# Ten weight buffers for the experts of a mixture layer: four gate and up pairs and two down buffers in place of three sets of three

**Profile.** The page is one execution under the profiler, slowest core; times in us unless marked ns, Lnnn a source line. Parts: engine busy times, 40 slices in busy tenths (PEclk is TensorE's granted clock), DMA queues, the critical chain, the costliest instruction groups (busy, mean ns, idle before and its releaser), DMA issues.

```text
span 699.0 us, 7951 instructions
## 1 busy us (share of the span) xinstructions
PE 603.2 (86%) x3056; PEld 471.3 (67%) x3056; DVE 521.7 (75%) x667; ACT 329.1 (47%) x445; POOL 142.7 (20%) x101
## 2 busy tenths in 40 slices
PE   0879999999999979999999999943999999999820
PEld 0269778889887656556678888833788887778510
DVE  1573599999999876998964420699999978888077
ACT  5143124241103655566655221363588777777242
POOL 0002000005995000000232342011132312213400
PEclk9989999999999989999999999985999999999975
DMA  7972955555102100000334500088799999997173
GB/s 281 412 269 92 356 181 181 181 188 197 44 1 86 61 1 0 1 0 1 121 120 156 186 1 1 0 319 307 306 386 407 387 352 369 371 349 293 38 301 150
DMA packets 42028, 130.26 MB, mean 186 GB/s; under 512 B 9728, under 2 KB 18532, under 8 KB 32392
## 3 DMA queue, kind: packets, MB, share of 16 engines
q1 hardware_dynamic: 33816, 117.30, 44.3%
q0 software_dynamic: 5760, 11.55, 4.4%
q10 hardware_dynamic: 2416, 0.92, 0.5%
HBM read 126.96 MB, written 14.32 MB: 202 GB/s over the span
## 4 chain that ended last, share of the span: by engine, by line
PE 46%; DVE 30%; DMA 17%; issue 3%; ACT 2%; SPq 1%; POOL 1%; ACTq 0%; DVEq 0%; POOLq 0%
DMA m_raw<-in_moe_w_down_dram 10%; DVE cy L1532 10%; PE ps L575 8%; PE ps L577 8%; PE ps L576 8%; DMA raw<-in_w_ada_dram 4%; PE ps L739 2%; PE ps L895 2%; PE ps L897 2%; PE ps L896 2%; DVE w_lo L1490 2%; PE ps L557 2%; DVE dn L1674 1%; DVE ss_qk L1647 1%; PE ps L867 1%
## 5 line engine op out<-in xcount | busy, mean ns | idle before, releaser
L1532 DVE SCALAR_TENSOR_TENSOR cy<-cu,tapw,cy 128x655 f32<-128x655 f32 x120 | 114.7, 956 | 3.5
L1952 DVE TENSOR_TENSOR gu_lo<-m_raw,gu_hi 128x2048 fp32r<-128x2048 f32 x34 | 77.7, 2288 | 4.7 <-ACT gu_hi L1240 3.1
L1240 ACT ACTIVATE gu_hi<-m_raw 128x2048 fp32r<-128x2048 f32 x34 | 65.2, 1919 | 18.1 <-DMA m_raw<-in_moe_w_gate_dram 9.4
L1390 POOL TENSOR_TENSOR w_lo<-raw,w_hi 128x2048 fp32r<-128x2048 f32 x7 | 32.7, 4678 | 164.2 <-ACT w_hi L1169 164.2
L575 PE MATMUL ps<-w_hi,mix 128*128 128x512 f32 x140 | 54.9, 392 | 0.0
L577 PE MATMUL ps<-w_hi,mix 128*128 128x512 f32 x140 | 54.5, 390 | 0.0
L576 PE MATMUL ps<-w_lo,mix 128*128 128x512 f32 x140 | 54.5, 389 | 0.0
L895 PE MATMUL ps<-gu_hi,xt_h 128*128 128x512 f32 x128 | 51.4, 402 | 0.0
L897 PE MATMUL ps<-gu_hi,xt_l 128*128 128x512 f32 x128 | 50.1, 391 | 0.0
L896 PE MATMUL ps<-gu_lo,xt_h 128*128 128x512 f32 x128 | 49.8, 389 | 0.0
L615 PE MATMUL ps<-hT,w_hi 128*128 128x320 f32 x160 | 48.7, 312 | 0.0
(11 more groups left out here) (377 smaller groups left out, 1455.5 us busy)
## 6 DMA issues: line engine op xcount, KB each, us to landing
raw<-in_w_ada_dram SPq DMA_DIRECT2D x24, 1024.0 KB, 7.7
m_raw<-in_moe_w_gate_dram SPq DMA_DIRECT2D x17, 1024.0 KB, 10.0
m_raw<-in_moe_w_up_dram SPq DMA_DIRECT2D x17, 1024.0 KB, 13.1
m_raw<-in_moe_w_down_dram SPq DMA_DIRECT2D x16, 1024.0 KB, 15.1
raw<-in_w_in_dram SPq DMA_DIRECT2D x11, 1024.0 KB, 7.1
raw<-in_w_out_dram SPq DMA_DIRECT2D x8, 1024.0 KB, 5.3
h_rows<-h2k SPq DMA_DIRECT2D x5, 512.0 KB, 11.7
ya<-y_rows SPq DMA_DIRECT2D x5, 512.0 KB, 7.0
```

Source lines behind the costliest of these rows:

```text
L1240: act.activation(gu_hi[q][:, :, u * FF:(u + 1) * FF], m_raw[3 * s + u][:, :].rearrange("p (k n) -> p k n", k=KB), ACT.Copy).then_inc((g_hi ...
L1532: ins = dve.scalar_tensor_tensor(out=cy[:, blk, :], in0=cu[:, blk, i:i + CY], scalar=w, in1=cy[:, blk, :], op0=MUL, op1=ADD)
L1952: dve.tensor_tensor(gu_lo[s][:, u, :, :], m_raw[3 * s + u][:, :].rearrange("p (k n) -> p k n", k=KB), gu_hi[q][:, :, u * FF:(u + 1) * FF]. ...
```

**Timings so far.**

| what | value |
|---|---|
| median of 3 runs | 699.84 us (698.92 to 701.35) |
| the profiled execution: time, span | 701.13 us, 699.0 us |
| busy over the span: TensorE, VectorE, ScalarE | 86%, 75%, 47% |
| 520 to 540 us: TensorE busy, DMA share, rate | 20.00 us, 1.01, 414 GB/s |
| 580 to 600 us: TensorE busy, DMA share, rate | 18.47 us, 0.93, 361 GB/s |
| transfer of a down chunk in the chain that ended last | 10% of the span |
| one subtraction of a gate or up chunk (L1952), one copy (L1240) | 2288 ns, 1919 ns |
| granted TensorE clock, mean | 0.953 |

**Reference program.**

```python
D_MODEL = 1024; N_EXPERTS = 16; EXPERT_FF = 256        # 512 sample + 128 prompt tokens, float32
hid = silu(einsum('td,edf->tef', x, moe_w_gate)) * einsum('td,edf->tef', x, moe_w_up)
out = einsum('tef,efd->td', hid * gates[:, :, None], moe_w_down)
x = x + g2 * out                                       # then a final RMS norm
```

**Patch.** The nine chunk buffers in three sets become ten: eight in four pairs for gate and up, two for down. The tenth lies in a region that small tables use before, so the second expert's down chunk waits for the router's logits. A down chunk is asked for ahead of the pair of the same turn. ScalarE copies the down chunk of expert i in turn i behind the tokens' copy, ahead of the second copy of the pair (before: that of i+1, at the end of turn i, and two ahead of the loop). VectorE makes its lower part last in turn i (before: second), and the up chunk's lower part of i+1 in turn i (before: of i+2, last). The vectors `g2t` are loaded when the down product of the last expert is done, and the squares of the final norm go to PSUM.

```diff
+PAIRS, DOWNS = 4, 2
-    M_SLOT = [R1 + 8192 * n for n in range(5)] + [R2 + 8192 * n for n in range(4)]
+    M_SLOT = [R1 + 8192 * n for n in range(4)] + [R2 + 8192 * n for n in range(4)] + [R1 + 32768, L]
...
+        sp.wait_ge(lg_ps, 3)
         load_weights(sp, 1, 1, 2)
         sp.wait_ge(xg_in[0], 16)
-        for m in range(3):
-            load_weights(sp, 2, 2, m)
-
-        for i in range(NE + 2 - SETS):
+        for i in range(2, PAIRS):
+            load_weights(sp, i, i, 0)
+            load_weights(sp, i, i, 1)
+
+        for i in range(NE):
...
-            if i + SETS <= NE:
-                sp.wait_ge(hid_made[raw_set(i)], set_count(i))
-                load_weights(sp, i + SETS if i + SETS < NE else first_e, raw_set(i), 0)
-                load_weights(sp, i + SETS if i + SETS < NE else first_e, raw_set(i), 1)
-            if i >= 1 and i - 1 + SETS < NE:
+            if i >= 1 and i - 1 + DOWNS < NE:
                 sp.wait_ge(dn_ps, i)
-                load_weights(sp, i - 1 + SETS, raw_set(i - 1), 2)
+                load_weights(sp, i - 1 + DOWNS if i - 1 + DOWNS < NE else first_e, i - 1 + DOWNS, 2)
+            if i + PAIRS <= NE:
+                sp.wait_ge(hid_made[gu_set(i)], gu_count(i))
+                load_weights(sp, i + PAIRS if i + PAIRS < NE else first_e, i + PAIRS, 0)
+                load_weights(sp, i + PAIRS if i + PAIRS < NE else first_e, i + PAIRS, 1)
+        sp.wait_ge(dn_ps, NE)
         for cnd in range(2):
             sp.dma_start(g2t[:, cnd, :], row[cnd, 3].partition_broadcast(P)).then_inc(g1_in, 16)
...
         act.wait_ge(lg_ps, 2)
-        down_hi(0)
...
-        down_hi(1)
...
             hidden_hi(i)
             if i + 2 <= NE:
                 tokens_hi(i + 2)
+            down_hi(i)
+            if i + 2 <= NE:
                 gate_up_hi(i + 2, 1)
-            if i >= 1 and i + 1 < NE:
-                down_hi(i + 1)
...
-            act.activation(ysq[t % 2][:, :], x[:, t, :], ACT.Square, accum_out=ss[:, t:t + 1]).then_inc(sq_made, 1)
+            act.activation(pair(2 + t % 2, D), x[:, t, :], ACT.Square, accum_out=ss[:, t:t + 1]).then_inc(sq_made, 1)
...
-        pool.wait_ge(dn_ps, NE - SETS + 1)
+        pool.wait_ge(dn_ps, NE - DOWNS + 1)
...
         gate_up_lo(1, 0)
-        gate_up_lo(1, 1)
         for i in range(NE):
...
             hidden(i)
             if i == 0:
                 late_lists()
-            down_lo(i)
+            gate_up_lo(i + 1, 1)
             if i + 2 <= NE:
                 gate_up_lo(i + 2, 0)
             hidden_lo(i)
             if i + 2 <= NE:
                 tokens_lo(i + 2)
-                gate_up_lo(i + 2, 1)
+            down_lo(i)
```

More of the change, by code:

```diff
@@ L58 @@
 N_LIST1 = NTILE + 2 - NE + NTILE + 2
-SETS = 3
+PAIRS, DOWNS = 4, 2
 def build(nc, x_prompt, x_sample, cache_k, cache_v, c, c_ctx, w_ada, b_ada, norm_mix, norm_ffn, w_in, w_out,
@@ L190, in build @@
     ovf = rsmall("ovf", [N_OV])
-    M_SLOT = [R1 + 8192 * n for n in range(5)] + [R2 + 8192 * n for n in range(4)]
+    M_SLOT = [R1 + 8192 * n for n in range(4)] + [R2 + 8192 * n for n in range(4)] + [R1 + 32768, L]
     m_raw = [at(f"m_raw{n}", [CHUNK], o) for n, o in enumerate(M_SLOT)]
[L194 to L198, removed]
+    gu_lo = [at(f"gu_lo{s}", [2, KB, FF], M_SLOT[2 * s], f32r) for s in range(PAIRS)]
+    assert all(M_SLOT[2 * s + 1] == M_SLOT[2 * s] + 8192 for s in range(PAIRS))
+    gu_raw = at("gu_raw", [2, KB, FF], M_SLOT[2 * (NE % PAIRS)])
+    d_raw = at("d_raw", [2, D], M_SLOT[2 * PAIRS + NE % DOWNS])
+    d_lo = [at(f"d_lo{s}", [2, D], M_SLOT[s], f32r) for s in (2 * PAIRS, 2 * PAIRS + 1)]
     gu_hi = [at(f"gu_hi{q}", [KB, 2 * FF], R, f32r) for q, R in enumerate((RAW, HL))]
@@ L214, in build @@
     ht_f = at("ht_f", [2, P], L + 30720)
-    Y_SLOT = [M_SLOT[n] for n in (0, 1, 2, 6, 7)]
+    Y_SLOT = [M_SLOT[n] for n in (2, 3, 5, 6, 7)]
     ya = [at(f"ya{t}", [D], Y_SLOT[t]) for t in range(TT)]
     yb = [at(f"yb{t}", [D], Y_SLOT[t] + 4096) for t in range(TT)]
-    ysq = [at(f"ysq{s}", [D], M_SLOT[8] + 4096 * s) for s in range(2)]
     ident, ones = small("ident", [P]), small("ones", [P])
@@ L279, in build @@
         "gsub_made gexp_made A_made rank_ps gates_made hot_made idx_ps idx_made np_made iota_in xg_clear next_gu_in next_d_in")
-    m_in = [sem(f"m_in{n}") for n in range(3 * SETS)]
-    hid_made = [sem(f"hid_made{s}") for s in range(SETS)]
+    m_in = [sem(f"m_in{n}") for n in range(2 * PAIRS + DOWNS)]
+    hid_made = [sem(f"hid_made{s}") for s in range(PAIRS)]
     xg_in = [sem(f"xg_in{q}") for q in range(2)]
@@ L343, in mixrow, with gu_set, gu_count, d_set @@
         return mix1[:, k] if k < 4 else mix2[:, k] if k < 8 else mix2[:, k - 8] if k < 12 else mix1[:, k - 8]
-    def raw_set(i):
-        return i % SETS if isinstance(i, int) else NE % SETS
+    def gu_set(i):
+        return i % PAIRS if isinstance(i, int) else NE % PAIRS
+    def gu_count(i):
+        return i // PAIRS + 1 if isinstance(i, int) else i - (NE - NE // PAIRS - 1)
+    def d_set(i):
+        return i % DOWNS if isinstance(i, int) else NE % DOWNS
+    def d_count(i):
+        return i // DOWNS + 1 if isinstance(i, int) else i - (NE - NE // DOWNS - 1)
     def hi_set(i):
@@ L355, in xt_set, with load_weights @@
         return i % 2 if isinstance(i, int) else 0
-    def set_count(i):
-        return i // SETS + 1 if isinstance(i, int) else i - (NE - NE // SETS - 1)
-    def load_weights(eng, e, q, m):
+    def load_weights(eng, e, i, m):
         at_e = slice(e, e + 1) if isinstance(e, int) else bass.ds(e, 1)
         src = (w_g, w_u, w_d)[m][:, at_e, :, :].rearrange("p a k n -> p (a k) n")
-        eng.dma_start(m_raw[3 * q + m][:, :].rearrange("p (k n) -> p k n", k=KB if m < 2 else 2), src).then_inc(m_in[3 * q + m], 16)
+        n = 2 * gu_set(i) + m if m < 2 else 2 * PAIRS + d_set(i)
+        eng.dma_start(m_raw[n][:, :].rearrange("p (k n) -> p k n", k=KB if m < 2 else 2), src).then_inc(m_in[n], 16)
     UNITS = HEADS + KV
@@ L492, in _ @@
             store_rows(t)
+        sp.wait_ge(lg_ps, 3)
         load_weights(sp, 1, 1, 2)
         sp.wait_ge(xg_in[0], 16)
-        for m in range(3):
-            load_weights(sp, 2, 2, m)
-        for i in range(NE + 2 - SETS):
-            if i + SETS == NE:
+        for i in range(2, PAIRS):
+            load_weights(sp, i, i, 0)
+            load_weights(sp, i, i, 1)
+        for i in range(NE):
+            if i + PAIRS == NE:
                 sp.wait_ge(np_made, 1)
@@ L870, in gate_up @@
         def gate_up(i):
-            q, s = hi_set(i), raw_set(i)
+            q, s = hi_set(i), gu_set(i)
             out = bank(2 + q)
@@ L900, in hidden_T @@
         def hidden_T(i):
-            pe.wait_ge(hid_made[raw_set(i)], set_count(i))
+            pe.wait_ge(hid_made[gu_set(i)], gu_count(i))
             if not isinstance(i, int):
@@ L921, in down @@
                 return
-            q, s = hi_set(i), raw_set(i)
+            q, s = hi_set(i), d_set(i)
             pe.wait_ge(ht_lo, i + 1)
@@ L1236, in gate_up_hi @@
         def gate_up_hi(i, u):
-            q, s = hi_set(i), raw_set(i)
-            act.wait_ge(m_in[3 * s + u], 16 * set_count(i))
-            act.activation(gu_hi[q][:, :, u * FF:(u + 1) * FF], m_raw[3 * s + u][:, :].rearrange("p (k n) -> p k n", k=KB),
+            q, n = hi_set(i), 2 * gu_set(i) + u
+            act.wait_ge(m_in[n], 16 * gu_count(i))
+            act.activation(gu_hi[q][:, :, u * FF:(u + 1) * FF], m_raw[n][:, :].rearrange("p (k n) -> p k n", k=KB),
                            ACT.Copy).then_inc((g_hi, u_hi)[u], 1)
         def down_hi(i):
-            q, s = hi_set(i), raw_set(i)
-            act.wait_ge(m_in[3 * s + 2], 16 * set_count(i))
-            act.activation(d_hi[q][:, :, :].rearrange("p f n -> p (f n)"), m_raw[3 * s + 2][:, :], ACT.Copy).then_inc(dh_made, 1)
+            q, n = hi_set(i), 2 * PAIRS + d_set(i)
+            act.wait_ge(m_in[n], 16 * d_count(i))
+            act.activation(d_hi[q][:, :, :].rearrange("p f n -> p (f n)"), m_raw[n][:, :], ACT.Copy).then_inc(dh_made, 1)
         gate_up_hi(0, 0)
@@ L1430, in _ @@
         with pool.Fori(0, extra) as r:
-            pool.wait_ge(hid_made[NE % SETS], r + (NE // SETS + 1))
+            pool.wait_ge(hid_made[NE % PAIRS], r + (NE // PAIRS + 1))
             pool.wait_ge(next_d_in, r * 16 + 16)
@@ L1948, in gate_up_lo @@
         def gate_up_lo(i, u):
-            q, s = hi_set(i), raw_set(i)
+            q, s = hi_set(i), gu_set(i)
             dve.wait_ge((g_hi, u_hi)[u], i + 1)
-            dve.tensor_tensor(gu_lo[s][:, u, :, :], m_raw[3 * s + u][:, :].rearrange("p (k n) -> p k n", k=KB),
+            dve.tensor_tensor(gu_lo[s][:, u, :, :], m_raw[2 * s + u][:, :].rearrange("p (k n) -> p k n", k=KB),
                               gu_hi[q][:, :, u * FF:(u + 1) * FF].bitcast(f32), SUB).then_inc(gu_split, 1)
@@ L1962, in hidden @@
             dve.wait_ge(sg_made, i + 1)
```

(6 more changed lines are left out.)

**Estimate beforehand.** It took the expert tiles to be bound by engine work at 9.34 us, later by waits for down weights, and after the change by a 9.53 us loop: 699.8 + 2.1 (start) - 2.5 (tiles) = 699.4 us, range 696.8 to 702.6.

**Effect.** The edit hardly moved the run time (+0.45%).

| | before | changed |
|---|---|---|
| median of 15 runs each, us | 701.36 (698.6 to 704.12) | 705.03 (701.21 to 708.25) |
| ratio to before, 95% interval | 1 | 1.0045 (1.0026 to 1.0063) |
| span of the profiled execution, us | 699.0 | 703.5 |
| transfers of down chunks in the chain that ended last | 10% of the span | not among its listed lines |
| median request to landing, down chunk / up chunk, us | 15.1 / 13.1 | 11.3 / 16.0 |

The account below looks back on a forecast made before the run.

Parts of the forecast that it names:

- The forecast's term for the fifteen tiles: Expert tiles: 9.70 us each before, about 9.53 us after, so 15 x (9.70 - 9.53) = 2.5 us come back.
- A longer loop: Expert tiles: down halves made in the turn of their use close a loop of about 9.53 us a tile.
- Two microseconds at the start: Ahead of the first down product: subtractions now precede its own, so it starts about 505.6 instead of 503.5 us, 2.1 later.
- the second expert's late up part: Start: the second expert's up part, no longer split early, costs nothing beyond the 2.1 us delay of the first down product.
- the fourth pair and the earlier request should remove these waits, as the queue then stays filled: Expert tiles: a fourth gate and up pair and earlier down requests end the waits for late weights, 5.4 us.
- 5.4 us of waits: Expert tiles before the change: time lost to late weights, from fifteen tiles of 9.70 us against 9.34 us.
- 16.38 us in the first such wait: Later expert tiles before: ScalarE's copy of the down weights' upper part waits for their transfer, holding up its turn.
- The end: After the expert tiles: about unchanged, as the two gate vectors, loaded later, are wanted only at 668 us.
- The rival for the slower side: Expert tiles: transfers at their limit still arrive late, longer loop adds, 9.75 us a tile, 702.7 us; slower side's chance 0.25.

**Why the prediction was wrong.**

The prediction was 699.4 us, against 699.84 before, no difference; the kernel became 0.45% slower, 705.03 against 701.36 us in 15 runs each. The main cause: the new order of the halves costs some 2 us at the start and 2.5 us over the tiles, about as foreseen, but the waits for weights that should have paid for it stayed, because the transfers could not keep up with the bytes of a tile. Of 6.3 us of waits, 4.6 us stayed, and with half of the down bytes none was left. The forecast's term for the fifteen tiles was 2.5 us less; measured in the profiles it was 0.8 us more (146.31 against 145.47 us). Of the distance from 699.4 to 705.03 us, 1.5 us is only that 15 runs put the kernel before at 701.36 instead of 699.84.

- **A longer loop: right.** It forecast that making the down halves in the turn of their use closes a loop of 9.53 us a tile instead of 9.34. The tiles without a wait took 9.49 us against 9.34. With the down transfers cut to half, where no wait is left, the changed kernel took 141.74 us for the tiles and the old one 139.21.
- **Two microseconds at the start: right in cause, in this profile too small.** It forecast 2.1 us, by the subtractions that now precede the first down subtraction, which it let end at about 505.6 us; it ended at 505.75. TensorE's own wait for the second expert's late up part it took to lie inside that delay. With the clock at full, two kernels with the same order showed 1.8 us (12.38 and 12.36 us from the first gate copy to the first output copy, against 10.55), and there it does: TensorE waited 1.09 us for the up part and then still 0.2 us for the down part. In the profiled execution of the changed kernel it was 2.9 us: TensorE waited from about 498.8 to 499.9 us for the late subtraction, and the granted clock then stood at 0.51 for 3 us. Among five profiled kernels in which TensorE waited so for the late up part, one showed that fall. With the second expert's up part split early again the kernel took 703.65 us, a ratio of 1.0021 instead of 1.0045, with intervals that overlap.
- **The failed step: "the fourth pair and the earlier request should remove these waits, as the queue then stays filled".** The queue did stay filled, a DMA share of 1.00 from 520 to 580 us, but it did not catch up. With the down transfers halved the old kernel moved 345 GB/s at 9.34 us a tile, 3.22 MB; with the other half, 0.52 MB, a tile moves 3.75 MB. At 9.49 us that asks for 395 GB/s, and the engines moved 384 while fully busy, which is 9.76 us a tile. So the lag grew: a down chunk landed 4.8 us after its request at 510 us and 13.9 us after that of 586.6 us, and from 576 us on ScalarE waited for down chunks, in all 4.0 us in six waits. With three sets of buffers and only the new order of the halves the kernel took 706.66 us, ratio 1.0056, and its tiles 147.8 us; the tenth buffer and the earlier request together gave 1.5 us of that back and put the first long tile off from 567 to 576.5 us. Halving the down transfers took the old kernel to 0.9903 and the changed one to 0.9968 of before, and no wait was left in either: the bytes were the limit, not the moment of the request alone.
- **What the rate leaves open.** The six late tiles took 10.03 to 10.76 us, 10.27 in the mean, more than the 9.76 us at full share. The DMA share was 0.94 from 580 to 630 us, 0.49 from 608 to 610 with three chunks asked for and not landed. So, by an estimate from these numbers, the full rate accounts for some 0.3 us of the 0.8 that such a tile loses against 9.49 us, and the gaps of the DMA engines for the rest; what makes the gaps stays open. That the mean of all fifteen tiles is 9.75 us is chance: it mixes tiles of 9.49, the late ones and a last one of 8.75 us.
- **The margin was small, and the page did not settle it.** The prediction counted 5.4 us of waits as gone and never divided a tile's bytes by a rate. The table ahead of it had 414 GB/s at a share of 1.01, by which 3.75 MB take 9.06 us; by the 398 GB/s of 507 to 550 us in the same kernel they take 9.42 us, just under the tile of 9.49, and by the 384 of the changed kernel 9.76. The division would have shown a margin too small to count on, and not the loss. The Trainium skill, DMA: Bandwidth & Descriptors, section "Where 436 GB/s comes from", gives a ceiling of 435 GB/s for the port side and about 358 GB/s per core for transfers from HBM, and says the latter binds; by the second figure 3.75 MB would take an estimated 10.5 us a tile. The trace lies above it, 384 GB/s over 60 us and up to 414 over 20, so here the measured rate decides.
- **Sizes and readings of the waits.** The forecast took 5.4 us by setting all fifteen tiles against 9.34 us; with the down transfers halved they took 139.21 us, as the last one is shorter (8.45 us), so the waits were 6.3 us. Its "16.38 us in the first such wait" is the time from request to landing: ScalarE waited 1.48 us for that chunk, and its first wait, 0.47 us, was for the copy at 548.55 us.
- **Two buffers for down chunks.** The prediction did not weigh that a down chunk now has two buffers instead of three. The earlier request makes up for a part: with the pair asked for ahead of the down chunk, the old order, the kernel took 708.54 us, ratio 1.0083, so the earlier request is worth some 0.4%. The price of two buffers is also to be read in the trace: until the first down product is done, 12 chunks of 1 MB can be asked for, against 13 before, and from 506 to 510 us the DMA share is 0.14 (before 0.80, and 0.49 from 503 to 506 us). That hole was not tested by itself.
- **The end: right.** It was forecast as about unchanged. From the sixteenth output copy to the end it took 47.2 us against 46.8, and 46.9 to 47.4 in the other kernels. The later load of the two gate vectors, and the squares in PSUM, cost nothing that shows.
- **The rival for the slower side.** The prediction named transfers at their limit that still arrive late, with the longer loop on top, 9.75 us a tile and 702.7 us. In kind this is what happened, 0.41% over the 699.84 us that it started from, where 0.45% was measured; it was given too little weight. That its tile agrees to 0.01 us is chance, as said above.

Left open: the time up to the first gate copy, ahead of everything that the change should touch, wandered from 496.15 to 499.55 us among the single profiles, on average 1.1 us later in the kernels with the new order. One profile each can't tell whether that is chance.

**What to carry to other kernels.**

Before counting waits for a transfer as recoverable by more buffers, divide the bytes of one round by the rate seen where the DMA share is 1.0: if that is longer than the round of the engines, or within a few per cent of it, don't count the waits as gone. Here a tenth buffer and an earlier request took away 1.5 us of waits, and half of the down bytes took away all of them. When work is moved closer to its use, write down the whole chain from one use to the next with every engine in it, for it may become the new round; and look at the first round by itself, where nothing hides the move.

**What the runs showed of the hardware.**

- Granted clock. TensorE waited about 1 us at 498.8 us, after a stretch with gaps, and in one of five profiles the clock was then at half, 1.2 GHz, from about 500 to 503 us (matmuls of 512 columns 0.43 us apart instead of 0.23); it cost about 1.1 us. The Trainium skill, TensorE: Matmul & The Clock Gate, Part 1, names the same two levels, the lower one for an idle engine; the trace agrees on the levels. The four other profiles had the same wait of 1.09 us and stayed at a granted clock of 1.00.
- Rate of transfers. With the same kinds of transfers the DMA engines, at a share of 1.00, moved 398 GB/s from 507 to 550 us before and 384 GB/s from 520 to 580 us after the change. A difference of that size decides whether a tile of 3.75 MB takes 9.42 or 9.76 us; what makes it was not tested.
